# A Fourier stage split by the parity of the frequency, and a last weight unit finished one token block at a time

## The chip, the cores and the metric

The kernel runs on one core of one Trainium2 chip. A time is the device time of one execution in microseconds (us). Five engines work side by side: TensorE (PE in the profile, with its weight loads as PEld), VectorE (DVE), ScalarE (ACT), GpSimd (POOL) and SyncE (SP), which here issues all DMA transfers. They meet only through semaphores.

## The reference, cut to what matters

Two layers follow each other on 256 tokens of width 2048, in float32: a first block (a gated delta-rule branch, a Fourier branch, an MLP of width 8192) and a second one (spatial gating, a state-space branch, attention over a memory, a gated merge). The change touches two places.

```
def fourier_branch(f, w_lin):                 # first block; f is 256 x 1024, 8 groups of 128
    fg = f.astype(float32).reshape(b, t, 8, 128)
    fr = real(fft2(fg, axes=(1, 3), norm="ortho"))      # over the 256 tokens and inside a group
    return fr.reshape(b, t, 1024) @ w_lin
...
    out = merged @ w_out                      # end of the second block
    return x + rms_norm_2(out, post_g)        # out * rsqrt(mean(out^2) + eps) * post_g
```

The real part of the two-dimensional transform of a group F (256 tokens by 128) is cosine times F times cosine, less sine times F times sine: a product over the tokens first and one inside the group after it.

## The kernel before, in words

**Weights.** Nearly all work is matrix products with streamed weights. A weight matrix is cut into chunks of 512 columns (`CHUNKS`), a chunk into units of 4 x 128 rows (1 MB each, 394 in all). For each unit SP loads `raw`, ACT rounds it into `w_hi`, DVE forms the rest `w_lo = raw - w_hi` (the function `split`, L814 and L1257), both two units ahead of PE. PE then runs 24 matmuls of 512 columns (`unit`, L2071 to L2073): 4 row blocks k, 2 token blocks t, 3 products (hi x hi, hi x lo, lo x hi). The two token blocks of a chunk gather in two PSUM banks of `acc`, and behind the chunk's last unit ACT or DVE empties them (`empty`).

**Order.** Each engine walks over the same 394 slots. A slot is the unit's first half on PE (k = 0, 1), the steps of place 2n, its second half (k = 2, 3), and the steps of place 2n + 1. `schedule` writes by hand which step stands at which place; on ACT and DVE the split of a later unit and the emptying of a finished chunk stand between the two places. Every engine keeps its own order, so a step is late as soon as anything ahead of it is.

**Fourier stage.** The chunks of `w_f` are units 0 to 7. ACT empties them into `f_rows` (two token blocks of 1024 columns). Steps `fourier` 0 to 8 stand at the second place of slots 8 to 16. Step g does two things on PE, both in plain float32: the group transform of group g - 1 (L2176, L2177: two matmuls of 256 columns, cosine and minus sine, into bank `f_out`), and the token transform of group g (L2182: two matmuls, one for each token block, of 512 columns, 256 cosines and 256 sines, into bank `f_time`). ACT copies `f_time` to `fp` (L950) and `f_out` to `b_hi` (L946), DVE forms `b_lo` (L1475). The constants `dft` (1280 columns) come by one DMA at the start.

**End.** The last chunk belongs to `w_out`. For its other three chunks DVE takes statistics of `acc` (L1441) and writes `y_rows = acc * post_gain` (L1442). For the last one it does so behind the last unit, for both token blocks; then come the inverse of the mean square (`inverse`, L1316 to L1329), the square root on ACT (L870), four additions of the residual of 1024 columns (L1998), and four stores of 512 KB on SP (L799), each behind its addition.

Of the kernel before, what the change touches and what calls it, by code (L numbers as in the profile page):

```python
# [22 lines left out]
P = 128  # L23
# [8 lines left out]
KU = 4  # L32
# [4 lines left out]
EARLY = 2  # L37
EPS = 1e-6
NPIECE = 8
LEVELS = (1, 2, 4, 8, 16, 32)  # L40
MAGIC = 12582912.0
TWO_PI = (6.28125, 0.0019340515136718750, 1.2556659146e-06)
# [46 lines left out]
def emptied(i, by):  # L89

    return EMPTIED[2 * i + (by == "dve")]
# [29 lines left out]
def mask_constants():  # L121

    r, c = np.meshgrid(np.arange(P), np.arange(P), indexing="ij")
    same = r // 64 == c // 64
    out = {"ident": r == c, "ones": r >= 0, "LE": same & (r <= c), "GE": same & (r >= c),
           "GT": same & (r > c), "LT": same & (r < c), "causal": r <= c,
           "chunk": np.concatenate([r // 64 == 0, r // 64 == 1], 1)}
    half = slice(0, 64)
    packed = lambda m: np.concatenate([m[half, half], m[half, half]], 0)
    lower = [(r // (2 * s) == c // (2 * s)) & (r // s % 2 == 1) & (c // s % 2 == 0) for s in LEVELS]  # L130
    out["upto"] = np.concatenate([packed(r <= c), packed(r >= c), packed(r <= c)], 1)
    out["unit"] = packed(r == c)
    out["level"] = np.concatenate([packed(x) for m in lower for x in (m.T, m)] +
                                  [packed(lower[0]), packed(lower[0].T)], 1)
    out = {k: v.astype(np.float32) for k, v in out.items()}
    t = np.arange(T)
    a = 2 * np.pi * np.outer(t, t) / T
    cs = np.concatenate([np.cos(a), np.sin(a)], 1) / np.sqrt(T)
    d = np.arange(P)
    b = 2 * np.pi * np.outer(d, d) / P  # L140
    dft = np.concatenate([cs.reshape(NT, P, 2 * T)[0], cs.reshape(NT, P, 2 * T)[1],
                          np.cos(b) / np.sqrt(P), -np.sin(b) / np.sqrt(P)], 1)
    return out, dft.astype(np.float32)


# [11 lines left out]


SSM_PLACES = 7


def schedule():
# [9 lines left out]
    put(f + 4, "decays")  # L172
    for g in range(9):
        put(f + g, "fourier", g)
    for half in (0, 1):
        for x, name in enumerate(("w_q", "w_k")):
            at = 2 * end(name, half) + 1
            put_at(at, "conv_in", half, x, 0)
            put_at(at + 2, "conv_in", half, x, 1)
            put_at(at + 4, "conv_silu", half, x)  # L180
            put_at(at + 6, "conv_norm", half, x)
            if x:
                put_at(at + 8, "conv_root", half)
        at = end("w_v", half)
        steps = delta_steps(half)
        places = 2 * ((end("w_q", 1) - 4 if half == 0 else end("w_gate_a", 3) - 1) - at) - 1
        for i, step in enumerate(steps):
            put_at(2 * at + 1 + i * places // len(steps), *step)
# [130 lines left out]
def build(nc, t_in, out, old, new):  # L319

    with ExitStack() as ctx:
# [59 lines left out]
        stage = region("stage", 56, [P, 4, NW])  # L381
        gate_in = region("gate_in", 56, [P, 2, NT, NW])
        work_b = at("work_b", bb + 16 * KB, [P, 8, NW])
        dft = region("dft", 40, [P, 1280])
        fp = region("fp", 36, [P, 2, NW])
        padT = at("padT", bb + 16 * KB, [P, 4, 260])
        convT = at("convT", bb + 16 * KB + 4160, [P, 4, T])
# [234 lines left out]
        def _(sp):  # L622
# [154 lines left out]
            while n < UNITS:  # L777
# [15 lines left out]
                if n != LOOP0 and n not in ends:  # L793
                    run_steps(me, steps, 2 * n)
                    run_steps(me, steps, 2 * n + 1)
            for t in range(NT):
                for h in range(2):
                    sp.wait_ge(dve_done, me.at(f"out{t}{h}"))
                    sp.dma_start(out[0, t * P:(t + 1) * P, h * W:(h + 1) * W], y_rows[:, t, h * W:(h + 1) * W])\  # L799
                        .then_inc(out_stored, 16)  # L800
            sp.wait_ge(out_stored, 16 * 2 * NT)


        @block.scalar
        def _(act):
# [137 lines left out]
            def fourier(g):  # L943
                if g >= 1:
                    act.wait_ge(pe_done, me.at(f"fourier{g}.out"))
                    act.activation(b_hi[0][:, g - 1, :], bank_of("f_out", g)[:, 0:T], ACT.Copy)\  # L946
                        .then_inc(act_done, me.done(f"fourier{g}.hi"))
                if g < 8:
                    act.wait_ge(pe_done, me.at(f"fourier{g}.time"))
                    act.activation(fp[:, g % 2, :], bank_of("f_time", g), ACT.Copy)\  # L950
                        .then_inc(act_done, me.done(f"fourier{g}.P"))

            def conv_in(half, x, part):
# [162 lines left out]
                ts_user[:] = [f"hidden{NPIECE - 2}.1.0"] * 2  # L1116

            drive(me, slot_work, after_loop)
            root("out", RMS["out"], NT)


        @block.gpsimd
        def _(pool):
            me = Side("pool", pool, done, old, new)

            def pads(half):
                if half == 0:
                    pool.wait_ge(act_done, me.at("levels"))
                else:
                    pool.wait_ge(pe_done, me.at("scan0.3.out.PE"))  # L1130
                    pool.wait_ge(dve_done, me.at("scan0.3.out.DVE"))
                    pool.wait_ge(act_done, me.at("scan0.3.vnew"))
                pool.memset(padT[:, :, 0:2], 0.0).then_inc(pool_done, me.done())
                pool.memset(padT[:, :, 258:260], 0.0).then_inc(pool_done, me.done("pad0" if half == 0 else "pad1"))

            def key_rows(half):
                pool.wait_ge(pe_done, me.at("fourier8.out"))
# [90 lines left out]
            def ssm_small(part):  # L1228
                if part != 2:
# [7 lines left out]
                pool.memset(c_out[:, :, :, :], 0.0).then_inc(pool_done, me.done("c_out.zero"))  # L1237

            steps = {"conv_in": lambda half, x, part: pads(half) if (x, part) == (0, 0) else None,
                     "key_rows": key_rows, "gram": gram, "decay": decay, "turn": turn, "solve_x": solve_x,  # L1240
                     "scan_new": scan_new, "ssm": ssm, "sg_norm": sg_norm, "ssm_small": ssm_small}
            for n in range(UNITS):
                if not LOOP0 <= n < LOOP0 + LOOP_UNITS:
# [5 lines left out]
        def _(dve):  # L1249
# [729 lines left out]
            def slot_work(n):  # L1979
                run_steps(me, steps, 2 * n)  # L1980
                if n + AHEAD < UNITS:
                    split(n + AHEAD)
                if n in CHUNK_END:
                    empty(CHUNK_END[n])
                run_steps(me, steps, 2 * n + 1)

# [2 lines left out]

            drive(me, slot_work, after_loop)  # L1990

            inverse("out", NT, 4, RMS["out"])
            dve.wait_ge(act_done, me.at("out.rinv"))
            dve.wait_ge(dve_emptied, emptied(len(CHUNKS) - 1, "dve"))
            for t in range(NT):
                for h in range(2):
                    c = slice(h * W, (h + 1) * W)
                    dve.scalar_tensor_tensor(y_rows[:, t, c], y_rows[:, t, c], rms("out", t), x_rows[:, t, c],  # L1998
                                             ALU.mult, ALU.add).then_inc(dve_done, me.done(f"out{t}{h}"))


        @block.tensor
        def _(pe):
# [33 lines left out]
            def unit(n, part):  # L2037
# [19 lines left out]
                order = [(k, t) for k in ks for t in range(NT)]  # L2057
                if n < EARLY:
                    order = [(k, t) for t in range(NT) for k in ks]
                for k, t in order:  # L2060
                    if n < EARLY:
                        pe.wait_ge(act_done, me.at(f"x.{2 * u + t}.hi"))
                        pe.wait_ge(dve_done, me.at(f"x.{2 * u + t}.lo"))
                        pe.wait_ge(early_lo, KU * n + k + 1)
                    hi, lo = op(KU * u + k)
                    wh = w_hi[:, n % HIGH, k * NW:(k + 1) * NW]
                    wl = w_lo[:, n % RAW, k * NW:(k + 1) * NW]
                    tk = slice(t * P, (t + 1) * P)
                    o = acc[:, i % 2, t, :]
                    first, last = u == 0 and k == 0, u == units - 1 and k == KU - 1  # L2070
                    pe.matmul(o, hi[:, tk], wh, start=first, stop=False)  # L2071
                    pe.matmul(o, hi[:, tk], wl, start=False, stop=False)  # L2072
                    ins = pe.matmul(o, lo[:, tk], wh, start=False, stop=last)  # L2073
                if part == 1:
                    ins.then_inc(pe_used, 1)

# [90 lines left out]

            def fourier(g):
                if g == 0:
                    pe.wait_ge(act_emptied, emptied(INDEX[("w_f", 1)], "act"))  # L2170
                    pe.wait_ge(loaded["dft"], 16)
                if g >= 1:
                    pe.wait_ge(act_done, me.at(f"fourier{g - 1}.P"))
                    b = take_bank("f_out", g, f"fourier{g}.lo")
                    x = fp[:, (g - 1) % 2, :]
                    pe.matmul(b[:, 0:T], dft[:, 1024:1152], x[:, 0:T], start=True, stop=False)  # L2176
                    pe.matmul(b[:, 0:T], dft[:, 1152:1280], x[:, T:2 * T], start=False, stop=True)\  # L2177
                        .then_inc(pe_done, me.done(f"fourier{g}.out"))
                if g < 8:
                    b = take_bank("f_time", g, f"fourier{g}.P")  # L2180
                    for t in range(NT):
                        ins = pe.matmul(b, f_rows[:, t, g * P:(g + 1) * P], dft[:, t * NW:(t + 1) * NW],  # L2182
                                        start=t == 0, stop=t == 1)
                    ins.then_inc(pe_done, me.done(f"fourier{g}.time"))

            def conv_in(half, x, part):
# [357 lines left out]
```

## Time and profile before

| | |
|---|---|
| time, median of 3 runs (lowest to highest) | 2469.17 us (2468.76 to 2470.74) |
| time of the profiled execution | 2468.13 us |
| its span, first to last instruction | 2466.3 us |
| PE busy | 2437.7 us, 99% |
| DVE, ACT, POOL busy | 62%, 42%, 11% |
| granted clock of TensorE, mean | 0.998 |

The profiled execution lies 1.04 us under the median. A row names a line, an engine, an operation, the tiles, and in most views the busy time and the mean duration. A float32 matmul shows as two records of PE, each with its weight load; a matmul on `w_hi`, `w_lo` and their operands shows as one. A PE record's duration runs from its start to a modelled end and overlaps the next; what one costs in a stream is the distance from start to start, and the chain of waits counts it so.

### The profile page before, as it was taken

Reading aid. Unit: us, or ns where it says so; the run is one execution under the profiler, and the core shown is the slowest. Engines: PE = TensorE matmul, PEld = TensorE weight load, DVE = VectorE, ACT = ScalarE, POOL = GpSimd, SP = SyncE. Lnnn points to the kernel's source line nnn. Section 1 sums busy time; section 2 is a strip of 40 time slices with the busy share of each in tenths; the row PEclk is TensorE's granted clock in tenths of the full one; section 3 lists DMA queues with packets and bytes.
Section 4 is the critical chain, followed back from the end, with each engine's and each line's share of the span. In section 5 each row is a group of like instructions: output and inputs, shape, how many; then the busy total and the mean of one; then the engine's idle time right before and its main releaser. Section 6 shows DMA issues by size and latency. Waiting matters only on the chain.

```text
span 2466.3 us, 31871 instructions
## 1 busy us (share of the span) xinstructions
PE 2437.7 (99%) x13450; PEld 1995.1 (81%) x13450; DVE 1534.6 (62%) x1525; ACT 1031.7 (42%) x859; POOL 267.7 (11%) x222
## 2 busy tenths in 40 slices
PE   8999999999999999999999999999999999999997
PEld 7788888878888887887888888887777778888886
DVE  6465466557676445455445467789999965446664
ACT  4453345324334443433443434443434444544332
POOL 0002200210000000000000000045566400000000
PEclk9999999999999999999999999999999999999999
DMA  7343444346754555455555556675555576566653
GB/s 269 114 151 130 144 168 170 118 137 241 262 200 175 182 193 188 172 191 185 188 189 195 187 200 202 223 243 189 190 195 193 191 280 235 173 240 224 256 196 137
DMA packets 84094, 475.72 MB, mean 193 GB/s; under 512 B 8688, under 2 KB 8816, under 8 KB 32368
## 3 DMA queue, kind: packets, MB, share of 16 engines
q1 hardware_dynamic: 83952, 473.64, 54.8%
q8 instruction: 112, 1.84, 0.3%
q14 instruction: 30, 0.25, 0.0%
HBM read 450.54 MB, written 23.07 MB: 192 GB/s over the span
## 4 chain that ended last, share of the span: by engine, by line
PE 97%; DVE 1%; DMA 1%; issue 0%; ACT 0%; SPq 0%; DVEq 0%; ACTq 0%
PE acc L2071 30%; PE acc L2073 29%; PE acc L2072 29%; PE banks L2229 3%; PE banks L2082 2%; PE banks L2285 1%; PE banks L2352 1%; PE banks L2365 1%; PE banks L2182 1%; DMA av<-spilled 0%; PE banks L2405 0%; PE banks L2387 0%; PE banks L2203 0%; DMA c_in<-in_c_im 0%; DMA raw<-in_w 0%
## 5 line engine op out<-in xcount | busy, mean ns | idle before, releaser
L1257 DVE TENSOR_TENSOR w_lo<-raw,w_hi 128x2048 fp32r<-128x2048 f32 x394 | 908.2, 2308 | 560.6 <-ACT w_hi L815 559.6
L815 ACT ACTIVATE w_hi<-raw 128x2048 fp32r<-128x2048 f32 x394 | 751.7, 1914 | 600.7 <-DMA raw<-in_w 600.5
L2071 PE MATMUL acc<-w_hi,a_hi 128*128 128x512 f32 x2112 | 842.3, 399 | 9.5 <-DVE x_rows L1421 3.8
L2072 PE MATMUL acc<-w_lo,a_hi 128*128 128x512 f32 x2112 | 824.6, 390 | 0.0
L2073 PE MATMUL acc<-w_hi,a_lo 128*128 128x512 f32 x2112 | 824.4, 390 | 0.0
L2071 PEld LDWEIGHTS acc<-w_hi,a_hi 128*128 128x128 f32 x2112 | 397.2, 188 | 110.1 <-issue 21.8
L2073 PEld LDWEIGHTS acc<-w_hi,a_lo 128*128 128x128 f32 x2112 | 397.3, 188 | 85.0
L2072 PEld LDWEIGHTS acc<-w_lo,a_hi 128*128 128x128 f32 x2112 | 397.6, 188 | 79.8 <-issue 1.4
L2071 PE MATMUL acc<-w_hi,b_hi 128*128 128x512 f32 x928 | 364.2, 392 | 0.0
L2073 PE MATMUL acc<-w_hi,b_lo 128*128 128x512 f32 x928 | 361.5, 390 | 0.0
L2072 PE MATMUL acc<-w_lo,b_hi 128*128 128x512 f32 x928 | 361.2, 389 | 0.0
L2073 PEld LDWEIGHTS acc<-w_hi,b_lo 128*128 128x128 f32 x928 | 174.2, 188 | 36.6
L2072 PEld LDWEIGHTS acc<-w_lo,b_hi 128*128 128x128 f32 x928 | 174.4, 188 | 35.3
L2071 PEld LDWEIGHTS acc<-w_hi,b_hi 128*128 128x128 f32 x928 | 174.3, 188 | 35.0
L1237 POOL MEMSET c_out<- 128x2048 f32 x1 | 1.8, 1814 | 1035.2 <-DMA spilled<-stage_b 1035.2
L902 ACT ACTIVATE stage<-acc,stats 128x512 f32<-128x512 f32 x72 | 45.6, 686 | 123.7 <-PE acc L2073 123.7
L1421 DVE TENSOR_TENSOR x_rows<-x_rows,acc 128x512 f32<-128x512 f32 x72 | 46.2, 683 | 37.6 <-PE acc L2073 37.6
L1207 POOL TENSOR_TENSOR rot<-pow_a,pow_b 128x256 f32<-128x256 f32 x32 | 47.6, 1487 | 174.6 <-DVE s_out L1856 129.3
L1842 DVE TENSOR_TENSOR_SCAN prod<-rad,prod 128x256 f32<-128x256 f32 x64 | 58.2, 969 | 0.6
L2071 PE MATMUL acc<-w_hi,m_hi 128*128 128x512 f32 x128 | 50.6, 395 | 0.0
L2072 PE MATMUL acc<-w_lo,m_hi 128*128 128x512 f32 x128 | 50.5, 395 | 0.0
L2073 PE MATMUL acc<-w_hi,m_lo 128*128 128x512 f32 x128 | 50.5, 394 | 0.0
(349 smaller groups left out, 1636.2 us busy)
## 6 DMA issues: line engine op xcount, KB each, us to landing
raw<-in_w SPq DMA_DIRECT2D x395, 1024.0 KB, 4.9
spilled<-stage SPq DMA_DIRECT2D x72, 256.0 KB, 6.0
gate_in<-spilled SPq DMA_DIRECT2D x20, 512.0 KB, 5.9
x_rows<-in_x SPq DMA_DIRECT2D x4, 512.0 KB, 8.4
x_rows<-in_x SPq DMA_DIRECT2D x1, 2048.0 KB, 9.4
mem_rows<-in_mem SPq DMA_DIRECT2D x2, 1024.0 KB, 6.5
spilled<-stage_b SPq DMA_DIRECT2D x8, 256.0 KB, 5.9
out<-y_rows SPq DMA_DIRECT2D x4, 512.0 KB, 2.7
```

What stands on the lines that cost most here:

```text
L815: act.activation(w_hi[:, n % HIGH, :], raw[:, n % RAW, :], ACT.Copy)\
L902: act.activation(dst, src, func, scale=rms(norm, t)).then_inc(act_emptied, 1)
L1207: pool.tensor_tensor(c_[:, g], pa[0][:, g], pb[0][:, g], ALU.mult).then_inc(pool_done, me.done())
L1257: dve.tensor_tensor(w_lo[:, n % RAW, :], raw[:, n % RAW, :], w_hi[:, n % HIGH, :].bitcast(F32), ALU.subtract).then_inc(lo_split, 1)
L1421: ins = dve.tensor_tensor(x_rows[:, t, cs], x_rows[:, t, cs], src, ALU.add)
L1842: dve.tensor_tensor_scan(pr[z + 1][:, g], r_, pr[z][:, g], 0.0, ALU.mult, ALU.add)\
L2071: pe.matmul(o, hi[:, tk], wh, start=first, stop=False)
L2072: pe.matmul(o, hi[:, tk], wl, start=False, stop=False)
L2073: ins = pe.matmul(o, lo[:, tk], wh, start=False, stop=last)
L2082: ins = pe.transpose(b[:, q * P:(q + 1) * P], src(q), ident)
L2182: ins = pe.matmul(b, f_rows[:, t, g * P:(g + 1) * P], dft[:, t * NW:(t + 1) * NW], start=t == 0, stop=t == 1)
L2229: ins = pe.matmul(b[rs, cs], lhs[rs, cs], rhs(k, rs), start=True, stop=True)
```

## The change

The Fourier stage uses that a frequency's parity decides how the two token blocks combine. 128 tokens hold a whole number of turns of an even frequency and half a turn more of an odd one, so rows t and t + 128 may be added before the product for the even ones and subtracted for the odd ones. A new step `fold` on POOL writes the sum and the difference of the two blocks of `f_rows` into `folded`, 512 columns of groups at a time. The token transform is then one matmul for even and one for odd frequencies, each over 128 folded rows and 130 columns (65 cosines, 65 sines): frequencies 0 to 129. ACT writes them to `fp` in order of frequency, even and odd interleaved. The frequencies above 128 mirror those under it: the group transform writes columns 0 to 128 of its result with cosine and minus sine, and columns 129 to 255 with cosine and plus sine, reading `fp` backwards. `dft` shrinks to 644 columns.

In the last unit PE does token block 0 in the first half and token block 1 in the second. Statistics, inverse, root and product with `post_gain` of block 0 follow its half; those of block 1 follow the end. Five additions, the last two of 512 columns, and five stores replace four.

```diff
+HF = 65
+FINAL_DVE = ((0, 0, 2), (0, 2, 4), (1, 0, 2), (1, 2, 3), (1, 3, 4))
 # schedule
+    put(FIRST[1], "fold", 0)
+    put(f - 1, "fold", 1)
 # SP, end
-            for t in range(NT):
-                for h in range(2):
-                    sp.wait_ge(dve_done, me.at(f"out{t}{h}"))
-                    sp.dma_start(out[0, t * P:(t + 1) * P, h * W:(h + 1) * W], ...)
+            for t, n0, n1 in FINAL_DVE:
+                sp.wait_ge(dve_done, me.at(f"out{t}{n0}"))
+                sp.dma_start(out[0, t * P:(t + 1) * P, n0 * NW:n1 * NW], ...)
 # ACT, fourier
-                    act.activation(fp[:, g % 2, :], bank_of("f_time", g), ACT.Copy)\
+                    by = lambda order: "p (r z m) -> p r z m" if order else "p (z m r) -> p r z m"
+                    act.activation(fp[:, g % 2, 0:4 * HF].rearrange(by(0), r=2, z=2),
+                                   bank_of("f_time", g)[:, 0:4 * HF].rearrange(by(1), r=2, z=2), ACT.Copy)\
 # ACT, end
-            root("out", RMS["out"], NT)
+            for t in range(NT):
+                root(f"out{t}", RMS["out"] + t, 1)
 # POOL
+            def fold(n):
+                cs = slice(n * NW, (n + 1) * NW)
+                pool.wait_ge(act_emptied, emptied(INDEX[("w_f", n)], "act"))
+                for r, op in enumerate((ALU.add, ALU.subtract)):
+                    pool.tensor_tensor(folded[:, r, cs], f_rows[:, 0, cs], f_rows[:, 1, cs], op)\
+                        .then_inc(pool_done, me.done(f"fold{n}"))
 # DVE: no empty() for the last chunk; end
-            inverse("out", NT, 4, RMS["out"])
-            dve.wait_ge(act_done, me.at("out.rinv"))
 ...
+            last, cs = len(CHUNKS) - 1, slice(3 * NW, 4 * NW)
             for t in range(NT):
+                src = acc[:, last % 2, t, :]
+                if t == 0:
+                    dve.wait_ge(pe_done, me.at("last.t0"))
+                else:
+                    dve.wait_ge(pe_used, UNITS)
+                o = 24 * t + 18
+                dve.bn_stats(st_[:, o:o + 6], src).then_inc(dve_done, me.done())
+                inverse(f"out{t}", 1, 4, RMS["out"] + t, 24 * t)
+                dve.tensor_tensor(y_rows[:, t, cs], src, post_gain[:, cs], ALU.mult)...
+            dve.wait_ge(dve_done, me.here())
+            dve.wait_ge(dve_emptied, emptied(last - 1, "dve"))
+            for t, n0, n1 in FINAL_DVE:
+                dve.wait_ge(act_done, me.at(f"out{t}.rinv"))
+                ...
 # PE, unit
+                if n == UNITS - 1:
+                    order = [(k, part) for k in range(KU)]
 ...
+                if n == UNITS - 1 and part == 0:
+                    ins.then_inc(pe_done, me.done("last.t0"))
 # PE, fourier
-                    pe.wait_ge(act_emptied, emptied(INDEX[("w_f", 1)], "act"))
 ...
-                    pe.matmul(b[:, 0:T], dft[:, 1024:1152], x[:, 0:T], start=True, stop=False)
-                    pe.matmul(b[:, 0:T], dft[:, 1152:1280], x[:, T:2 * T], start=False, stop=True)\
+                    at = 4 * HF
+                    cos, neg, sin = (dft[:, at + P * i:at + P * (i + 1)] for i in range(3))
+                    pe.matmul(b[:, 0:129], cos, x[:, 0:129], start=True, stop=False)
+                    pe.matmul(b[:, 0:129], neg, x[:, 130:259], start=False, stop=True)
+                    pe.matmul(b[:, 129:256], cos, x[:, 127:0:-1], start=True, stop=False)
+                    pe.matmul(b[:, 129:256], sin, x[:, 257:130:-1], start=False, stop=True)\
                         .then_inc(pe_done, me.done(f"fourier{g}.out"))
                 if g < 8:
+                    pe.wait_ge(pool_done, me.at(f"fold{g // 4}"))
                     b = take_bank("f_time", g, f"fourier{g}.P")
-                    for t in range(NT):
-                        ins = pe.matmul(b, f_rows[:, t, g * P:(g + 1) * P], dft[:, t * NW:(t + 1) * NW],
-                                        start=t == 0, stop=t == 1)
+                    for r in range(2):
+                        c = slice(2 * HF * r, 2 * HF * (r + 1))
+                        ins = pe.matmul(b[:, c], folded[:, r, g * P:(g + 1) * P], dft[:, c], start=True, stop=True)
```

## Rows read from the trace of the kernel before

**Rows 1.** The page: busy time by engine; chain that ended last, by engine.
```profile
PE 2437.7 (99%) x13450; PEld 1995.1 (81%) x13450; DVE 1534.6 (62%) x1525; ACT 1031.7 (42%) x859; POOL 267.7 (11%) x222
...
PE 97%; DVE 1%; DMA 1%; issue 0%; ACT 0%; SPq 0%; DVEq 0%; ACTq 0%
```
**Rows 2.** Busy time by stretch: PE, PEld, DVE, ACT, POOL, clock, DMA share, GB/s.
```profile
10.00:55.00 45.00, 44.92 (x202) 37.03 (x203) 35.48 (x44) 25.48 (x26) 0.15 (x2) 1.00 0.74 282
69.00:140.00 71.00, 71.00 (x312) 54.15 (x311) 32.00 (x44) 35.26 (x44) 0.20 (x1) 1.00 0.35 120
```
**Rows 3.** Chain of waits in order of time (start us, us, what): last whole Fourier step.
```profile
129.01 0.43 PE banks L2176 x2
129.45 0.43 PE banks L2177 x2
129.88 1.72 PE banks L2182 x4
131.60 1.68 PE banks L2203 x16
```
**Rows 4.** Line L2182: PE's records, ns min/median/max, first and last start, form.
```profile
L2182 PE MATMUL banks<-dft,f_rows x32: 590/592/594, 69.2 to 131.0; 128*128 128x512 f32 x32
```
**Rows 5.** Chain of waits in order of time: the float32 matmuls of L2379, 128 columns each.
```profile
2029.98 3.57 PE banks L2379 x32
```
**Rows 6.** Line L2379: records of PE, columns as in rows 4.
```profile
L2379 PE MATMUL banks<-av,w_sg x32: 273/275/275, 2029.8 to 2033.3; 128*128 128x128 f32 x32
```
**Rows 7.** ACT in order of time (start us, us, what): `f_rows` twice, `fp`, `b_hi`.
```profile
44.53 1.24 ACT L902 ACTIVATE f_rows<-acc,stats 128x512 f32<-128x512 f32 x2
...
58.50 1.27 ACT L902 ACTIVATE f_rows<-acc,stats 128x512 f32<-128x512 f32 x2 [4.12 <-PE acc L2073]
...
71.14 0.60 ACT L950 ACTIVATE fp<-banks 128x512 f32<-128x512 f32 x1 [2.29 <-PE banks L2182]
...
77.95 0.38 ACT L946 ACTIVATE b_hi<-banks 128x256 fp32r<-128x256 f32 x1 [1.57 <-PE banks L2177]
```
**Rows 8.** POOL's groups: count, busy us, mean ns, idle before it and its releaser.
```profile
L1217 POOL TENSOR_TENSOR rot<-rot,ptmp 128x512 f32<-128x512 f32 x16 | 28.1, 1754 | 1.3
...
L1175 POOL TENSOR_TENSOR work_b<-work_b,levels 128x512 f32<-128x512 f32 x8 | 9.4, 1173 | 66.6 <-PE banks L2229 66.6
```
**Rows 9.** DVE in order of time: `w_lo` of unit 6 and of unit 10.
```profile
44.66 2.29 DVE L1257 TENSOR_TENSOR w_lo<-raw,w_hi 128x2048 fp32r<-128x2048 f32 x1 [1.95 <-ACT w_hi L815]
...
68.88 2.29 DVE L1257 TENSOR_TENSOR w_lo<-raw,w_hi 128x2048 fp32r<-128x2048 f32 x1 [12.17 <-ACT w_hi L815]
```
**Rows 10.** PE in order of time: first matmul of unit 6.
```profile
47.42 0.39 PE L2071 MATMUL acc<-w_hi,a_hi 128*128 128x512 f32 x1
```
**Rows 11.** Chain of waits in order of time: Fourier step 1 and unit 10's first matmul.
```profile
77.05 0.43 PE banks L2176 x2
...
79.63 0.23 PE acc L2071
```
**Rows 12.** DVE in order of time, from the last matmul's end.
```profile
2453.55 0.70 DVE L1441 BATCH_NORM_STATS2 stats<-acc 128x6 f32<-128x512 f32 x1 [12.68 <-PE acc L2073]
...
2455.36 0.67 DVE L1442 TENSOR_TENSOR y_rows<-acc,post_gain 128x512 f32<-128x512 f32 x1
2455.95 0.38 DVE L1316 BATCH_NORM_AGGREGATE stats<-stats 128x2 f32<-128x24 f32 x2
...
2456.95 0.17 DVE L1329 RECIPROCAL stats<-stats 128x2 f32<-128x2 f32 x1
2457.39 4.87 DVE L1998 SCALAR_TENSOR_TENSOR y_rows<-y_rows,stats,x_rows 128x1024 f32<-128x1024 f32 x4 [0.27 <-ACT stats L870]
```
**Rows 13.** SP in order of time: the four stores.
```profile
2458.70 3.92 SPq L799 DMA_DIRECT2D out<-y_rows  x4
```
**Rows 14.** Busy time by stretch at the end, columns as in rows 2.
```profile
2460.00:2461.00 1.00, 0.00 (x0) 0.00 (x0) 1.00 (x2) 0.00 (x0) 0.00 (x0) 0.50 1.04 426
...
2464.50:2465.00 0.50, 0.00 (x0) 0.00 (x0) 0.00 (x0) 0.00 (x0) 0.00 (x0) 0.50 0.14 33
```

More of the change, by code:

```diff
@@ L135, in mask_constants @@
     out = {k: v.astype(np.float32) for k, v in out.items()}
-    t = np.arange(T)
-    a = 2 * np.pi * np.outer(t, t) / T
-    cs = np.concatenate([np.cos(a), np.sin(a)], 1) / np.sqrt(T)
+    half = np.arange(T // 2)
+    time = []
+    for parity in range(2):
+        a = 2 * np.pi * np.outer(half, 2 * np.arange(HF) + parity) / T
+        time += [np.cos(a) / np.sqrt(T), np.sin(a) / np.sqrt(T)]
     d = np.arange(P)
     b = 2 * np.pi * np.outer(d, d) / P
-    dft = np.concatenate([cs.reshape(NT, P, 2 * T)[0], cs.reshape(NT, P, 2 * T)[1],
-                          np.cos(b) / np.sqrt(P), -np.sin(b) / np.sqrt(P)], 1)
+    dft = np.concatenate(time + [np.cos(b) / np.sqrt(P), -np.sin(b) / np.sqrt(P), np.sin(b) / np.sqrt(P)], 1)
     return out, dft.astype(np.float32)
@@ L383, in build @@
         work_b = at("work_b", bb + 16 * KB, [P, 8, NW])
-        dft = region("dft", 40, [P, 1280])
+        dft = region("dft", 40, [P, 4 * HF + 3 * P])
+        folded = region("folded", 8, [P, 2, W])
         fp = region("fp", 36, [P, 2, NW])
@@ L795, in _ @@
                     run_steps(me, steps, 2 * n + 1)
-            for t in range(NT):
-                for h in range(2):
-                    sp.wait_ge(dve_done, me.at(f"out{t}{h}"))
-                    sp.dma_start(out[0, t * P:(t + 1) * P, h * W:(h + 1) * W], y_rows[:, t, h * W:(h + 1) * W])\
-                        .then_inc(out_stored, 16)
-            sp.wait_ge(out_stored, 16 * 2 * NT)
+            for t, n0, n1 in FINAL_DVE:
+                sp.wait_ge(dve_done, me.at(f"out{t}{n0}"))
+                sp.dma_start(out[0, t * P:(t + 1) * P, n0 * NW:n1 * NW], y_rows[:, t, n0 * NW:n1 * NW])\
+                    .then_inc(out_stored, 16)
+            sp.wait_ge(out_stored, 16 * len(FINAL_DVE))
         @block.scalar
@@ L1239, in _ @@
             steps = {"conv_in": lambda half, x, part: pads(half) if (x, part) == (0, 0) else None,
-                     "key_rows": key_rows, "gram": gram, "decay": decay, "turn": turn, "solve_x": solve_x,
+                     "key_rows": key_rows, "gram": gram, "decay": decay, "turn": turn, "solve_x": solve_x, "fold": fold,
                      "scan_new": scan_new, "ssm": ssm, "sg_norm": sg_norm, "ssm_small": ssm_small}
@@ L1982, in slot_work @@
                     split(n + AHEAD)
-                if n in CHUNK_END:
+                if n in CHUNK_END and n < UNITS - 1:
                     empty(CHUNK_END[n])
@@ L1990, in _ @@
             drive(me, slot_work, after_loop)
-            inverse("out", NT, 4, RMS["out"])
-            dve.wait_ge(act_done, me.at("out.rinv"))
-            dve.wait_ge(dve_emptied, emptied(len(CHUNKS) - 1, "dve"))
+            last, cs = len(CHUNKS) - 1, slice(3 * NW, 4 * NW)
             for t in range(NT):
[L1996 to L1999, printed above, removed]
+                src = acc[:, last % 2, t, :]
[6 more added lines that the diff above has]
+                inverse(f"out{t}", 1, 4, RMS["out"] + t, 24 * t)
+                dve.tensor_tensor(y_rows[:, t, cs], src, post_gain[:, cs], ALU.mult).then_inc(dve_done, me.done(f"y_last{t}"))
+            dve.wait_ge(dve_done, me.here())
+            dve.wait_ge(dve_emptied, emptied(last - 1, "dve"))
+            for t, n0, n1 in FINAL_DVE:
+                dve.wait_ge(act_done, me.at(f"out{t}.rinv"))
+                c = slice(n0 * NW, n1 * NW)
+                dve.scalar_tensor_tensor(y_rows[:, t, c], y_rows[:, t, c], rms("out", t), x_rows[:, t, c],
+                                         ALU.mult, ALU.add).then_inc(dve_done, me.done(f"out{t}{n0}"))
         @block.tensor
```

## The prediction

> **What bounds the kernel now.** I read the busy times first: PE is busy 2437.7 us of the 2466.3 us span, and the chain that ended last is PE for 97% [rows 1]. So a microsecond taken off PE counts wherever PE has no idle time, and work of other engines counts only where PE or the end waits for it. The busy times by stretch say where that is: in the Fourier stage (69 to 140 us) PE is busy 71.00 of 71.00 us, in the stretch before it (10 to 55) 44.92 of 45, at a granted clock of 1.00, the upper level of 2.4 GHz [rows 2]. Behind PE's last matmul, at 2453.55, stands the other stretch that the change touches: 12.75 us in which DVE, then the stores, set the end [rows 12 to 14].
>
> **Fourier stage on PE.** In the chain of waits one whole step costs 0.43 (L2176) + 0.43 (L2177) + 1.72 us (L2182, two matmuls in four records) = 2.58 us, and the same at step 1 (77.05 to 79.63) [rows 3, 11]. Token and group transforms are done eight times each: 20.6 us in all. A record costs 1.72 / 4 = 0.430 us at 512 columns and 0.43 / 2 = 0.215 us at 256, so its price goes by the columns [rows 3, 4]. The change needs records of 127 to 130 columns. The nearest row is the spatial gating's: the same form, float32, 128 x 128 weights that change with every matmul, 128 columns, 32 records in 3.57 us, 0.1116 us each [rows 5, 6]. With it:
> - token transform: 2 matmuls = 4 records of 130 columns, 0.1133 each: 0.45 us in place of 1.72;
> - group transform: 4 matmuls in place of 2, that is 4 records of 129 columns (0.1125) and 4 of 127 (0.1107): 0.89 us in place of 0.86.
>
> A step costs 1.35 us in place of 2.58: 1.23 saved, 8 times, 9.9 us.
>
> Two things in this price have no row. Half of the group transform's records read `fp` backwards, and no matmul of before does. From below that costs nothing (PE's price went by columns in every row above); from above I take twice the price: 32 records x 0.111 = 3.6 us. I take nothing, which is where the rows stand. The other is whether a weight load hides under so short a matmul; [rows 5] says it does, and the rivals price the contrary.
>
> **What must be ready for it.** The folds are two POOL operations of 128 x 512 for each half. POOL's rows of that shape lie between 1.17 and 1.75 us [rows 8], so a fold takes 2.4 to 3.5 us. The first can start when `f_rows` of the first chunk is emptied, at 45.8, and is done by 49.3; step 0 stands at 69.2. The second starts at 59.8 and is done by 63.3; step 4, its first reader, stands halfway between step 1 at 77.1 and step 7 at 129.0, about 103 [rows 3, 4, 7, 11]. Covers of 20 and 40 us: nothing. POOL does no other work then (0.15 us until 55, 0.20 from 69 to 140) [rows 2], so nothing is queued behind a fold that anyone waits for; behind PE's new wait stands all of PE, but it finds the count reached. The folds read beside DVE's splits; the closest is `w_lo` of unit 6, ready at 46.95 and used at 47.42 [rows 9, 10]. If the first fold held DVE up for one whole operation there, PE would lose 1.2 - 0.5 = 0.7 us once; but the split starts 1.1 us before the fold can, so I take nothing.
>
> ACT's copy to `fp` shrinks from 512 to 260 columns: between the 0.38 us of a 256-column copy and the old 0.60 [rows 7], whatever the interleaved writing costs. PE reads it one unit later (ready at 71.74, read from 76.8) [rows 7, 11], so this neither gains nor loses. The smaller `dft` (644 columns, 322 KB, in place of 640) leaves the DMA queue sooner in a stretch in which PE doesn't wait [rows 2]: nothing.
>
> Does the shorter stage starve PE of weights? Unit 10's `w_lo` is done at 71.17 and PE comes to it at 79.63 [rows 9, 11]: 8.5 us of cover. DVE's split for it follows PE's progress of about one and a half slots before, so 1.23 us less for a slot takes some 2 us of that cover. Nothing is late next: PE goes on into the units behind, which keep their length, and all that follows moves up.
>
> **The end.** Before, from the last matmul's end to the first addition: 2453.55 to 2457.39, 3.84 us [rows 12]. Now block 0's statistics, inverse, root and product run while PE does block 1, 12 matmuls at 0.23 us [rows 11], 2.7 us. Behind the end stand for block 1 one statistics (0.70), the inverse (2456.03, where the product of 2455.36 ends, to 2457.12 is 1.09 with two aggregations; 1.0 with one), and the product (0.67) [rows 12]: 2.4 us with the wait for its end, so the first addition starts 1.4 us sooner. Block 0 needs the same 2.4 of the 2.7 us. ACT's root of block 1 lies under the product.
>
> The additions take 4.87 us as before, and one more instruction's start. The DMA engines, though, are full at 1.04 of their share, 426 GB/s, until 2464.5 [rows 14]: 2.1 MB take 5.0 us from the first store's start, whatever the pieces. The end therefore moves with the first store, which stood at 2458.70 [rows 13]: 1.4 us. From above: were the last store what ends it, its 256 KB in place of 512 give 0.6 us more (2.0). From below: were the last 512 KB, now in rows of 2 KB, to move at half the rate, 1.2 us would go (0.2 left). I take 1.4, the value of the queue that the row shows full. The last unit has the same 24 matmuls in another order, no cost.
>
> **Sum.** 9.9 + 1.4 = 11.3 us. The profiled execution took 2468.13 us (span 2466.3 and 1.8 around it): 2456.8. The median of the runs is 1.04 us above it, and so I put the new median at 2457.9 us, 0.46% under 2469.17.
>
> **Rivals.**
> 1. *Reading backwards costs double on PE.* For it: no row. Against: every row is priced by columns. 9.9 - 3.6 + 1.4 = 7.7: 2461.5.
> 2. *Weight loads show.* A float32 load by itself is seen where the matmul has one column: 16 records in 1.68 us, 0.105 each (L2203) [rows 3]. If half of it stood beside each of the 12 records of a step: 12 x (0.112 + 0.053) = 1.98, 0.60 x 8 + 1.4 = 6.2 us: 2463.0. Against it stands [rows 5]: load and matmul of 128 columns within 0.1116.
> The Trainium skill, "TensorE: Matmul & The Clock Gate", section "Back-to-back issue gap", speaks for it: in a stream of load and matmul pairs both set the distance, and at 128 columns it gives about 81 ns against 56 for the matmul alone. By that ratio a record would cost 0.16 us and the sum would be 6.5 us; this case's 0.1116 does not show the addition.
> 3. *No gain in the stage.* Loads wholly beside the matmuls: 12 x 0.217 = 2.60 us, no less than before; or PE waits for `w_lo`, DMA or a bank as long as it saved. Against: the 8.5 us of cover. What is left is the end, 1.4: 2467.8, within 0.2%.
> 4. *Slower: reading backwards is taken element by element.* Place: the 32 reversed records on PE, on the path to the last microsecond. They may cost 11.3 / 32 = 0.35 us more each, 0.46 in all, 4.2 times the price by columns, before the gain is gone; at six times, 0.67, they add 17.8 us: 2475.7. For it: nothing but the missing row.
>
> **How the numbers follow.** Forecast 0.80, rivals 1 to 4: 0.06, 0.04, 0.06, 0.04. A measurement of this kernel tells about 0.2% (4.9 us) from no change. Forecast and rivals 1 and 2 are faster by more: 0.90; rival 3 the same: 0.06; rival 4 slower: 0.04. The likeliest case reaches from 2455.5 (the end's upper bound, the lower runs of before) to 2459.5 (its lower bound, the 0.7 of unit 6). For the range I take in rivals 1 and 2, and one microsecond below: 2454.5 to 2463.
>
> **What would show it.** In the chain, L2182's successor at 0.45 us for four records and the group transform at 0.89 for eight; the same distance in forward and backward records; PE busy through the stage, now some 61 us long; the folds far ahead of their readers; the first addition 2.4 us behind the last matmul; DMA full from the first store on. Wrong would be distances near 0.16 or 0.22 (rivals 2, 3), backward records dearer than forward ones (1, 4), or PE waiting for `w_lo` in slots 9 to 17.

## The result, and the profile after

| | before | after |
|---|---|---|
| time, median (lowest to highest), us | 2469.95 (2468.76 to 2470.94), 4 runs | 2452.36 (2451.27 to 2454.28), 4 runs |
| profiled execution: time, span, us | 2468.13, 2466.3 | 2454.28, 2452.5 |
| PE's last matmul to the span's end, us | 12.75 | 10.97 |

The ratio is 0.9934 [0.9922, 0.9946]. The forecast was 2457.9 us, the range 2454.5 to 2463: the change gained 17.6 us where 11.3 were summed up. Direction and both summed terms hold; a third term of about 6 us was not in the sum at all. The profiled execution of before lies 1.8 us under its median and that of after 1.9 above, so the two profiles differ by 13.8 us and not by 17.6.

The page of after, the rows that answer to [rows 1]: busy time by engine, and the chain that ended last.

```profile
PE 2429.2 (99%) x13482; PEld 1996.0 (81%) x13482; DVE 1534.6 (63%) x1530; ACT 1030.0 (42%) x860; POOL 274.8 (11%) x226
...
PE 96%; DMA 1%; DVE 1%; ACT 1%; issue 0%; SPq 0%; DVEq 0%; ACTq 0%
```

PE's busy time fell by 8.5 us, the span by 13.8. So 5.3 us of the gain are time in which PE used to stand. 1.8 of them lie behind the last matmul; the other 3.5 are the first sign that more than the two planned terms moved.

**The Fourier stage.** The chain of waits of after, one whole step, answers to [rows 3] (start us, us, what):

```profile
116.15 0.22 PE banks L2206 x2
116.37 0.22 PE banks L2207 x2
116.59 0.22 PE banks L2208 x2
116.81 0.22 PE banks L2209 x2
117.04 0.45 PE banks L2216 x4
117.49 0.23 PE acc L2098
```

From 116.15 to 117.49 a step is 1.34 us, 2.58 before. L2208 and L2209 read `fp` backwards, L2206 and L2207 forwards: 0.22 us each for two records. PE's records of the same lines (ns min/median/max, first and last start), beside [rows 4, 6]:

```profile
L2216 PE MATMUL banks<-dft,folded x32: 272/276/427, 70.2 to 124.0; 128*128 128x130 f32 x32
```
```profile
L2206 PE MATMUL banks<-fp,dft x16: 271/273/357, 76.6 to 131.5; 128*128 128x129 f32 x16
```
```profile
L2208 PE MATMUL banks<-fp,dft x16: 273/275/420, 77.1 to 132.0; 128*128 128x127 f32 x16
```

Medians of 273 to 276 ns, as in [rows 6]; the maxima of 357 to 427 come from one step. The chain of after there, and the busy times of the stage and of that stretch (columns as in [rows 2]):

```profile
99.87 0.40 PE banks L2206 x2
100.27 0.43 PE banks L2207 x2
100.70 0.43 PE banks L2208 x2
101.13 0.43 PE banks L2209 x2
101.55 0.87 PE banks L2216 x4
102.42 1.41 PE banks L2228 x8
```
```profile
69.00:130.00 61.00, 61.00 (x331) 52.82 (x330) 32.12 (x44) 34.26 (x44) 0.00 (x0) 0.97 0.38 138
```

PE is busy 61.00 of 61.00 us, so nothing starves it. But this step costs 2.56 us instead of 1.34: the granted clock is at its lower level (1.2 GHz) from about 100 to 103.4, behind 24 records of narrow matmuls (L2191 and L2194, 8 and 16 columns) that PE had just run. With L2228 beside it some 1.7 us of the stage's gain are given back here. All four profiles of a kernel with the new stage show this dip, and three of the seven without it do, about 5 us later; the profile of before shows none. It seems to belong to the work around it, and the shorter stage may have made it surer; with four against three of seven that stays open. The stage's worth doesn't depend on it. Between the same two matmuls of PE, one ahead of the stage and one behind it, the four kernels with the new stage take 8.26 to 8.29 us less than before, and the three with the old stage and the dip 1.68 to 1.71 more: 9.9 to 10.0 us at the same clock.

**The folds and DVE.** POOL's and DVE's rows of after in order of time, beside [rows 8, 9], and then the row of PE that waited for DVE there (in brackets the idle time ahead of it and its releaser):

```profile
47.14 5.55 POOL L1148 TENSOR_TENSOR folded<-f_rows 128x512 f32<-128x512 f32 x2 [46.69 <-ACT f_rows L907]
60.86 2.53 POOL L1148 TENSOR_TENSOR folded<-f_rows 128x512 f32<-128x512 f32 x2 [8.17 <-ACT f_rows L907]
```
```profile
45.95 2.29 DVE L1272 TENSOR_TENSOR w_lo<-raw,w_hi 128x2048 fp32r<-128x2048 f32 x1 [1.96 <-ACT w_hi L820]
48.90 8.15 DVE L1272 TENSOR_TENSOR w_lo<-raw,w_hi 128x2048 fp32r<-128x2048 f32 x3 [0.65 <-ACT w_hi L820]
```
```profile
48.30 0.50 PE L2098 MATMUL acc<-w_hi,a_hi 128*128 128x512 f32 x1 [0.49 <-DVE w_lo L1272]
```

The first fold's operations take 2.78 us each beside DVE's splits, the second's 1.27 in a free stretch; three splits beside the first fold take 8.15 us instead of 3 x 2.29 = 6.87. The Trainium skill, "SBUF — State Buffer", section "Who interferes with whom", says that GpSimd and VectorE share one pair of memory ports, and only one of them has it at a time; the trace agrees in that both took longer. No cost for PE shows: `folded` is ready at 52.7 and read at 70.2. The 0.49 us that PE waits at 48.30 is not the fold's: that split ran its usual 2.29 us and began 1.3 us later than in [rows 9], behind ACT's `w_hi`. The kernel with the new end alone, which has no fold, waits 1.19 us at the same place, and two of the four kernels with folds show no idle time there.

**The end.** DVE, the stores and the busy times of after, beside [rows 12, 13, 14]:

```profile
2441.53 0.70 DVE L2015 BATCH_NORM_STATS2 stats<-acc 128x6 f32<-128x512 f32 x1 [0.36 <-PE acc L2100]
...
2443.13 0.17 DVE L1344 RECIPROCAL stats<-stats 128x1 f32<-128x1 f32 x1
2443.21 0.67 DVE L2017 TENSOR_TENSOR y_rows<-acc,post_gain 128x512 f32<-128x512 f32 x1
2443.92 5.00 DVE L2023 SCALAR_TENSOR_TENSOR y_rows<-y_rows,stats,x_rows 128x1024 f32<-128x1024 f32 x5
```
```profile
2445.23 4.05 SPq L804 DMA_DIRECT2D out<-y_rows  x5
```
```profile
2447.00:2448.00 1.00, 0.00 (x0) 0.00 (x0) 1.00 (x2) 0.00 (x0) 0.00 (x0) 0.50 1.05 430
2451.00:2451.50 0.50, 0.00 (x0) 0.00 (x0) 0.00 (x0) 0.00 (x0) 0.00 (x0) 0.50 0.32 119
```

The first addition starts 2.39 us behind the last matmul (3.84 before), the first store 3.70 (5.15 before): 1.45 us sooner, with the DMA engines full behind it. The span's end comes 1.78 us sooner; the other 0.33 lie in the tail. In before, a packet of a second queue that loads instructions (q14) comes 5.6 us behind the first store, inside the last one, and a remnant of the store still moves when most of the DMA engines are done. The queue in 2464 to 2464.8 us, and the busy times there:

```profile
q14 instruction: 1, 0.01, 2.4%
```
```profile
2465.00:2465.50 0.50, 0.00 (x0) 0.00 (x0) 0.00 (x0) 0.00 (x0) 0.00 (x0) 0.50 0.02 8
```

In after that packet comes 0.9 us ahead of the first store. All eleven profiles are alike in this: in the seven with the end of before the last data land 6.75 to 6.77 us behind the first store, in the four with the new end, where the packet comes ahead of the stores, 5.99 to 6.10. That the packet makes the difference is read from this alone; no run moved it by itself.

**What was not forecast.** The work order of all engines holds a loop: the MLP's pieces run three times through the same 32 slots. The trace of before, PE in order of time, at the first matmul of each turn and at the first one behind the loop:

```profile
803.17 0.47 PE L2071 MATMUL acc<-w_hi,a_hi 128*128 128x512 f32 x1
...
983.08 0.63 PE L2071 MATMUL acc<-w_hi,a_hi 128*128 128x512 f32 x1 [1.94 <-DVE x_rows L1421]
...
1164.53 0.49 PE L2071 MATMUL acc<-w_hi,a_hi 128*128 128x512 f32 x1 [1.89 <-DVE x_rows L1421]
...
1342.34 0.39 PE L2071 MATMUL acc<-w_hi,a_hi 128*128 128x512 f32 x1
```

The same four matmuls in after:

```profile
795.83 0.47 PE L2098 MATMUL acc<-w_hi,a_hi 128*128 128x512 f32 x1
...
973.64 0.39 PE L2098 MATMUL acc<-w_hi,a_hi 128*128 128x512 f32 x1
...
1151.32 0.39 PE L2098 MATMUL acc<-w_hi,a_hi 128*128 128x512 f32 x1
...
1329.00 0.39 PE L2098 MATMUL acc<-w_hi,a_hi 128*128 128x512 f32 x1
```

The three turns take 539.17 us before and 533.17 after: 6.0 us.

Busy times of before around the first stop, and the queue that loads instructions, in 980 to 1300 us (packets, MB, share):

```profile
980.00:983.00 3.00, 1.14 (x6) 0.60 (x4) 1.52 (x3) 1.91 (x1) 0.00 (x0) 1.00 0.27 46
983.00:985.00 2.00, 1.92 (x5) 1.54 (x6) 2.00 (x1) 0.00 (x0) 0.00 (x0) 0.57 0.92 381
```
```profile
q8 instruction: 16, 0.26, 0.3%
```

PE stands for 1.9 us at the end of the first and of the second turn, and behind the first stop the granted clock falls to the lower level (0.57 of full speed on average): eight records 0.43 us apart instead of 0.227. A stop costs 2.1 us from turn to turn (179.91 against 177.81), the slower records behind the first 1.7. In after these two stops are gone; its view of waits names for the units only

```profile
PE acc L2098 <- DVE a_lo L1308: 3.1, 1, 3.1
PE acc L2098 <- DVE w_lo L1272: 2.4, 2, 1.9
...
PE acc L2098 <- DVE pow_b L1798: 0.2, 1, 0.2
```

and in 980 to 1300 us no packet of the instruction queue is left. (Up to 980 us both kernels have 54: code is loaded all along, and what after does without is loading it again in the second and third turn.) Nothing of the change stands within 800 us of these places. The releaser that the row names, DVE's `x_rows`, is not the cause: in after PE begins the second turn at 973.64, before that operation starts (973.92).

### The profile page after: what moved, and what is told of

It reads as the page before. It is cut to its first block, busy times and chain, and to the rows that moved or that the text cites. A ratio compares the mean times of both kernels' runs of the same rounds, so it can differ in the third digit from the quotient of the medians.

```text
span 2452.5 us, 31953 instructions
## 1 busy us (share of the span) xinstructions
PE 2429.2 (99%) x13482; PEld 1996.0 (81%) x13482; DVE 1534.6 (63%) x1530; ACT 1030.0 (42%) x860; POOL 274.8 (11%) x226
## 4 chain that ended last, share of the span: by engine, by line
PE 96%; DMA 1%; DVE 1%; ACT 1%; issue 0%; SPq 0%; DVEq 0%; ACTq 0%
PE acc L2098 29%; PE acc L2100 29%; PE acc L2099 29%; PE banks L2262 3%; PE banks L2111 2%; PE banks L2318 1%; DMA raw<-in_w 1%; PE banks L2385 1%; PE banks L2398 1%; DVE w_lo L1272 0%; ACT w_hi L820 0%; DMA av<-spilled 0%; DVE stats L1324 0%; PE banks L2438 0%; PE banks L2420 0%; PE banks L2236 0%
```

## The experiments

**1. Where PE's loop lies in its code.** The changed kernel has 71 more PE instructions ahead of the loop: 16 more float32 matmuls, four instructions each (two loads, two matmuls), and 7 more waits. The loop itself has 1654 in both. The first kernel is the one before with 71 instructions that do nothing: waits on loads long complete, in the slots ahead of the loop.

```diff
 def slot_work(n):
     unit(n, 0)
     run_steps(me, steps, 2 * n)
+    if 20 <= n < LOOP0 and me.it is None:
+        for name in ("x_0", "x_1", "x_2", "x_3", "w_sc")[:min(5, padding[0])]:
+            pe.wait_ge(loaded[name], 16)
+            padding[0] -= 1
     unit(n, 1)
```

`padding` is set to 178 waits, which the compiled code packs into 71 instructions.

> The kernel before, with 71 more PE instructions ahead of the loop over the MLP pieces: waits on semaphores that were reached long before, two a slot from slot 20 on; nothing else differs. 71 is what the change adds to PE's code ahead of that loop (16 matmuls of four instructions, 7 waits). Theory A (place of the loop in PE's code): in the profile of before PE stands 1.94 and 1.89 us at the loop's two back edges and runs some records behind the first at 1.2 GHz, in that of after it doesn't stand there at all; the code's shift does this. Expected: both stalls gone, about 6 us faster than before (2464), no records of the instruction queue q8 in the second and third turn of the loop. Theory B (the missed gain lies in the Fourier stage, the end, or the moment at which the loop comes): stalls as before, 2470 within 1.5.

Measured: 2463.96 us against 2469.51, 0.9976 [0.9966, 0.9986]. Both stops are gone and the instruction queue is empty in 980 to 1300 us. Busy times of this kernel at the same place:

```profile
980.00:983.00 3.00, 3.00 (x15) 2.49 (x14) 1.20 (x2) 0.56 (x1) 0.00 (x0) 1.00 0.56 235
```

So instructions that do no work make the kernel before 5.6 us faster.

**2. The other way round.** The changed kernel with 184 such instructions, so that its loop lies 255 places behind that of the kernel before (71 + 184):

```diff
-padding = [178]
+padding = [463]
```

> The kernel after, with 184 more such waits on PE ahead of the loop, so that its loop starts 255 instructions further than in before, one short of a whole 256. Theory A (the place matters by its remainder in blocks of 256 instructions, as the Trainium skill, Runtime: NRT & Kernel Launch, section Instruction fetch mechanics, has code fetched): the stalls of before come back, about 6 us slower than after (2458 to 2459), q8 busy again in turns two and three. Theory B: 2452 to 2453.

Measured: 2458.39 us, 6.0 above after's 2452.36. The two were not measured side by side; the kernel before took 2469.51 us beside this one and 2469.95 beside after. In the traces the three turns take 539.0 us here and 533.17 in after. The stops are back, and 15 packets in 980 to 1300 us. Its view of waits:

```profile
PE acc L2098 <- DVE x_rows L1436: 3.6, 2, 1.9
```

**3. The change's two parts by themselves.** The kernel before with the Fourier stage alone (folds, `dft`, `fp`, both transforms), and with the end alone (last unit by block, its statistics, five additions and stores):

```diff
 # the stage alone
+    put(FIRST[1], "fold", 0)
+    put(f - 1, "fold", 1)
...
 # the end alone
+                if n == UNITS - 1:
+                    order = [(k, part) for k in range(KU)]
...
```

> The kernel before with the change's Fourier stage alone, the end as it was. Theory A: 9.9 us of the stage and 6 of the loop, less what a lower clock takes near 100 us: 2454 to 2455. Theory B with the stage worth what was predicted: 2460; a stage worth more shows as earlier ends of its steps, not at the loop.

> The kernel before with the change's end alone: last unit, statistics, additions and stores by token block, Fourier stage as it was; PE's code ahead of the loop is that of before. By the prediction 1.4 us less than before (2468.5); by the profile after 1.8 less (12.75 to 10.97 us from the last matmul's end to the span's end). Theories A and B both: stalls as before. A gain of 4 or more would put the missed microseconds here.

Measured: the stage alone 2454.41 us, 0.9943 [0.993, 0.9957], with no stops (its 71 instructions come with it); the end alone 2466.91, 0.9989 [0.998, 0.9998], with both stops as before (its profile also has the dip at the Fourier stage). With 1 and after these medians split the gain: 5.55 us from before to the padded kernel (the loop), 9.55 from there to the stage alone (the stage; 9.9 forecast), 2.05 from there to after (the end; 1.4 forecast). After comes from another set of runs, and the end alone gains 2.6 by its own medians, so the last share is known to some 0.5 us.

**4. Which places stall.** First two more paddings of the kernel before. The second was meant to carry 215 instructions, but its slots were used up at 184:

```diff
-padding = [178]
+padding = [325]      # 130 instructions
+padding = [538]      # 184
```

> The kernel before with 130 more satisfied PE waits ahead of the loop. Theory A, in blocks: the loop is 1654 PE instructions, 6.46 blocks of 256, so it lies in 7 blocks for 139 of 256 places one behind the other and in 8 for the others; 71 more is free of stalls and 0 or 255 more is not, so the free places begin between 1 and 71 more and end between 139 and 209 more. 130 must be free: no stall at the back edges, no q8 record in turns two and three, about 2464. Theory A without blocks (any other place of the code helps now and then): no forecast. Theory B': waits ahead of the loop help by themselves, the more the better: below 2464.

> The kernel before with 215 more satisfied PE waits ahead of the loop. Theory A, in blocks: 215 lies beyond the free places (they end at 209 at the latest): both stalls are there, q8 runs through all turns, 2469.5 within 1.5. Theory B' (waits help by themselves): 2464 or less.

Measured: 2466.28 us, 0.9989 [0.9979, 0.9998], and 2464.99, 0.9986 [0.9977, 0.9996], against 2468.21. No stop and no packet in 980 to 1300 us in either; the second expectation was for a place that the kernel did not reach. The gains of 1.9 and 3.2 us are smaller than in 1. In the traces both kernels gain the loop's 6.0 us in full (table below), and the clock elsewhere takes part of it back. The profile of the first has the dip at the Fourier stage (1.7 us) and another at 2020 us (0.9 us), where PE had waited 1.77 us for `w_lo`:

```profile
2020.00:2023.00 3.00, 3.00 (x9) 2.32 (x8) 3.00 (x2) 0.82 (x1) 0.00 (x0) 0.50 1.01 397
```

The profiled execution of the second has neither dip, and its span lies 6.1 us under that of before. All eleven profiles have that wait, of 1.7 to 2.3 us; the clock falls behind it in four (after, the end alone, 130 and 213 instructions), for 0.9 to 1.2 us. The other runs of the second reach to 2467.3; which dips they had is not on record.

Then two places at which the count of pieces and a narrow band around 0 differ, the first with a second group of waits in each slot:

```diff
-padding = [178]
+padding = [100]      # 40 instructions
+padding = [473]      # 213, with the lines below
...
     unit(n, 1)
+    if 20 <= n < LOOP0 and me.it is None:
+        for name in ("x_0", "x_1", "x_2", "x_3", "w_sc")[:min(5, padding[0])]:
+            pe.wait_ge(loaded[name], 16)
+            padding[0] -= 1
```

> The kernel before with satisfied waits that put PE's loop 213 instructions further back in its code (two groups of waits in a slot, so that the count is reached; the kernel called b_pad215 carries 184 and not 215, its slots were used up). Theory: PE's code is kept in pieces of 256 instructions, and the loop of 1654 instructions stalls at each turn where it touches 8 pieces and not where it touches 7. That gives a free band of 139 places in 256 and a stalled one of 117; with the free places 71, 130 and 184 and the stalled ones 0 and 255 it must begin between 185 and 210. So at 213 two stalls of about 1.9 us, some 16 packets of the instruction queue between 980 and 1300 us, and a span within 2 us of the kernel before. Rival (a narrow stalled band around 0 only): no stalls, no packets there, a span near 2461.

> The same with 40 instructions. Theory (a stalled band of 117 places that begins between 185 and 210 and so ends between 302 and 327, which is 46 to 71): at 40 the loop still stalls, two stalls of about 1.9 us, some 16 packets between 980 and 1300 us, a span within 2 us of the kernel before. Rival (a narrow band around 0): no stalls, a span near 2461.

Measured, one run each: 2467.07 and 2472.91 us against 2469.40. Both stall as the count of pieces has it, with 15 and 16 packets. The span with 213 lies 1.0 us under that of the profile before (2.3 under the run beside it), at the edge of the 2 us expected; that with 40 lies 4.8 over (3.5), a miss. PE in order of time in the kernel with 213, and in the one with 40:

```profile
981.92 0.49 PE L2071 MATMUL acc<-w_hi,a_hi 128*128 128x512 f32 x1 [1.73 <-DVE x_rows L1421]
...
1161.68 0.49 PE L2071 MATMUL acc<-w_hi,a_hi 128*128 128x512 f32 x1 [1.79 <-DVE x_rows L1421]
```
```profile
982.76 0.49 PE L2071 MATMUL acc<-w_hi,a_hi 128*128 128x512 f32 x1 [1.79 <-DVE x_rows L1421]
987.91 0.39 PE L2071 MATMUL acc<-w_hi,a_hi 128*128 128x512 f32 x1 [0.56 <-issue]
...
1164.63 0.49 PE L2071 MATMUL acc<-w_hi,a_hi 128*128 128x512 f32 x1 [1.60 <-DVE x_rows L1421]
1170.03 0.39 PE L2071 MATMUL acc<-w_hi,a_hi 128*128 128x512 f32 x1 [2.37 <-issue]
```

With 213 the clock stays up behind both stops, and the three turns take 1.9 us less than before's. With 40 the clock falls behind both, and PE stops a second time, some 5 us into each turn, and waits for nothing else that the profile shows ("issue"): 2.9 us more. The three turns take 4.4 us more than before's.

| places behind the kernel before | kernels | two stops | three turns, us |
|---|---|---|---|
| 0 | before, the end alone | yes | 539.17, 539.0 |
| 40 | padded | yes | 543.61 |
| 71 | after, after with four stores, the stage alone, padded | no | 533.17 each |
| 130, 184 | padded | no | 533.16, 533.17 |
| 213 | padded | yes | 537.25 |
| 255 | after, padded | yes | 539.0 |

The last column goes from the first matmul of the first turn to the first one behind the third. The 16 packets of 0.26 MB are 16 KB each. From 980 to 1161 us, from one stop of before to the next, there are nine:

```profile
q8 instruction: 9, 0.15, 0.3%
```

So where it stalls, the loop is loaded again at every turn. The Trainium skill, "Runtime: NRT & Kernel Launch", section "Instruction fetch mechanics", says that code comes in blocks of 16 KiB, 256 instructions, and that a taken branch to code outside what is held makes the engine wait for it. By that a loop of 1654 lies in seven blocks from 139 of 256 places and in eight from 117. The free places (71 to 184) and the stalled ones (213 to 296, which is 40) fit that count; that seven stay and eight don't is worked out from it and these eleven kernels, not seen directly. Nor is the period of 256 (0 and 255 are its only test), or what the ninth packet of a turn holds. The same section also speaks of a window of only two blocks; by that every kernel here would load the loop again at each turn, and the six without packets speak against it.

**5. Fewer stores at the end.** The changed kernel with four additions and stores of 1024 columns:

```diff
-FINAL_DVE = ((0, 0, 2), (0, 2, 4), (1, 0, 2), (1, 2, 3), (1, 3, 4))
+FINAL_DVE = ((0, 0, 2), (0, 2, 4), (1, 0, 2), (1, 2, 4))
```

> The kernel after with four additions and stores of 1024 columns at the end in place of five. The prediction's sum held the end to the first store and gave the smaller last store nothing, 0.6 us as its bound: by the sum the same time as after within 0.2 us, by the bound 0.6 us more, both too little for the runs; the trace tells it, from the first store's issue (7.3 us to the span's end in after, 7.6 in before).

Measured: 2451.95 us (2451.68 to 2452.68), 0.9932 [0.9916, 0.9949], after's time. From the first store to the span's end it takes 6.73 us (2443.67 to 2450.4), after 7.27, before 7.60. The smaller last store brings nothing that these runs can tell, and the shorter tail is there without it: the last data land 5.99 us behind the first store.

## Why the prediction was wrong, step by step

- **The step that failed** is "Nothing is late next: PE goes on into the units behind, which keep their length, and all that follows moves up". All that follows moved up, but the units behind did not keep their length: PE's loop became 6.0 us shorter (533.17 us in place of 539.17), by two stops of 1.9 us and the clock's fall behind the first. The added instructions were counted for their time alone, and not as something that moves all code behind them. Experiments 1 and 2 show it without the change's work: 5.6 us gained by padding before, 6.0 lost by padding after.
- It was in view: PE's idle time of 2466.3 - 2437.7 = 28.6 us in [rows 1] was never divided into its places. Beside the 12.75 us at the end the largest single waits are at the start (4.9 and 3.2 us); next come these two and one of 1.9 us for `w_lo`. These two have a releaser that makes no sense there, and instruction packets beside them. The trace alone could not have told whether moving the code would remove them, since where the code begins within a block is in no view; a gain of 0 to 6 us could have stood in the range.
- **Range:** its lower end doesn't follow from what is named for it. 2457.9 less 0.6 (the end's upper bound) and 1.04 (the lowest execution of before, the profiled one) is 2456.3, not 2455.5. The measured 2452.36 lies below either, so this did not decide.
- **Stage, right:** 1.35 us a step forecast, 1.34 measured away from the dip; 9.9 us forecast, 9.55 by medians, 9.9 to 10.0 in the traces at the same clock. In the profiled pair the dip takes back some 1.7 us, a cost that the forecast did not have either.
- **Backward reading, right at nothing:** 0.22 us for two records either way. Rivals 1 and 4 fall.
- **Weight loads, right:** records of 127 to 130 columns stand 0.11 us apart, as in [rows 5]. Rivals 2 and 3 fall; the 0.16 us that rival 2's ratio gave does not appear.
- **Folds, size wrong, cost right:** 5.55 us for the first, where 3.5 was the upper end; its cover was 20 us.
- **End, right in its mechanism, small in size:** 2.4 us to the first addition forecast, 2.39 measured; the first store moves 1.45 us, the whole end 1.78 in the profiled pair and 2.05 by medians, near the bound of 2.0. The term that was mis-sized is "The end therefore moves with the first store": the tail behind the first store became shorter too, its last data landing 0.7 us earlier. Experiment 5 says that this is not the smaller last store. What stands beside it in every profile is the packet of q14, inside the last store before and ahead of the stores after; as a cause that is argued, not tried.

The sum as measured, by medians: 9.55 + 5.55 + 2.05 = 17.15 us of 17.6. In the profiled pair: 9.9 + 6.0 + 1.8, less 1.7 and 1.0 for the dips of after at 100 and 2008 us, and less 1.0 by which its first 69 us took longer, is 14.0 of 13.8. Those first 69 us differ by up to 1.9 us among the eleven profiles, with and without folds.

## What to carry to other kernels

A change that adds or removes instructions ahead of a loop also moves the loop in the code, and that alone was worth about 6 us of 2469 here, more than half of what the edited stage saved. Before giving a gain to an edit, run the old kernel padded to the new one's instruction count. And divide the bounding engine's idle time into its places first: a stop at a loop's turn with an unlikely releaser, and packets of the instruction queue that go on through the later turns, point to code being loaded again.

## What the runs showed of the hardware that was not expected

- A loop of 1654 PE instructions runs three turns with no instruction packet in six kernels and is loaded again at each turn in five; a stop takes 1.6 to 1.9 us; with the loop 40 places on, a second one of 0.56 and of 2.37 us comes some 5 us behind it.
- A stop of 1.9 us can be followed by a granted clock at the lower level, with eight records 0.43 us apart, and need not be: before shows it behind its first stop only, the kernel with 40 behind both, the kernel with 213 behind neither. Likewise PE waits 1.7 to 2.3 us for `w_lo` at one place (2007 to 2026 us) in all eleven profiles, and the clock falls behind it in four.
- Matmuls whose moving operand is read backwards cost the same as forward ones: 0.22 us for two records of 127 columns.
- POOL's 128 x 512 additions took 2.78 us beside DVE's splits and 1.27 us without them.
- With an 8 KB instruction packet inside the last store, the last data landed 6.75 to 6.77 us behind the first store in seven profiles; with the packet ahead of the stores, 5.99 to 6.10 us in four.
